# Norm sums at another step, a key product in two column groups, and another order before the second attention

### What is the reference?

```python
def pool_mla_mixer(u, u_ctx, ctx_out, ang, in_w, pool_w, pool_scale, q_norm, q_up, kv_norm, kv_up, out_w):
    proj = u @ in_w
    kv_c_in = u_ctx @ in_w[:, kv0:]
    k_c, v_c = mla_keys_values(kv_c_in, kv_norm, kv_up, None)
    k_l, v_l = mla_keys_values(proj[..., kv0:], kv_norm, kv_up, ang)   # 32 rotated key columns, shared by 8 heads
    q_l = mla_queries(proj[..., POOL_W:kv0], q_norm, q_up, ang)
    o_l = blocked_attend(q_l, jnp.concatenate([k_c, k_l], axis=1), jnp.concatenate([v_c, v_l], axis=1))
    y_l = jnp.concatenate([multiscale_pool(proj[..., :POOL_W], pool_w, pool_scale),
                           o_l.reshape(b, n, MLA_HEADS * V_HEAD)], axis=-1) @ out_w
```

### Which lines change?

It does three things. The first of the two sums of squares in norm_sums, and the one in the end of down1, stand at step 10 in place of 4. The matmuls of krope alternate between tokens and context, whose results go to partitions 0 to 31 and 32 to 63 of the bank, and ScalarE moves the result out in two instructions. In the attention's first part qrot stands before vm on TensorE and VectorE; the pooled means go to POOLP's place in place of t4, without a wait for the rotated queries; and poolo stands behind the first two scores.

```diff
@@ -505,6 +505,8 @@
     for h in range(MH + 2):
         if h < MH:
             out += [("mla_scores", 2 * h), ("mla_scores", 2 * h + 1)]
+        if h == 0:
+            out += [("poolo", 0), ("poolo", 1)]
         if 1 <= h <= MH:
             out += [("mla_turn", 2 * h - 2), ("mla_turn", 2 * h - 1)]
         if h >= 2:
@@ -533,8 +535,8 @@
 
     out += [("poolp", 0), ("poolp", 1), ("qlat", 0), ("kvlat", 0), ("kvlat", 1), ("krope", 0)]
     out += [("qssq", 0), ("kvssq", 0), ("krot", 0)]
-    out += [("qh", j) for j in range(4)] + [("knope", j) for j in range(MH // 2)] + [("vm", j) for j in range(4)]
-    out += [("qrot", j) for j in range(4)] + [("poold", 0), ("poold", 1), ("poolo", 0), ("poolo", 1)]
+    out += [("qh", j) for j in range(4)] + [("knope", j) for j in range(MH // 2)] + [("qrot", j) for j in range(4)]
+    out += [("vm", j) for j in range(4)] + [("poold", 0), ("poold", 1)]
     out += mla_order()
     out += [("mixout", 0), ("mixout", 1), ("mean_first", 0), ("mixout", 2), ("ssq_first", 8), ("mixout", 3)]
     out += [("mean", 0), ("ssq", 8)] + ffn_products(2, False, 4) + [("mean", 1), ("ssq", 9)]
@@ -686,6 +688,7 @@
         HCX = feat(region(2))
         CTX = feat(region(3))
         POOLP = R[:, 0:1024].rearrange("p (a n) -> p a n", a=2)
+        POOLED = POOLP
         QL = feat(R[:, 1024:1536])
         KVL = R[:, 1536:2560].rearrange("p (a n) -> p a n", a=2)
         KM = region(1, 2).rearrange("p (h n) -> p h n", n=512)
@@ -1008,7 +1011,7 @@
 
             def norm_sums(n, half, count):
                 name = "ssq" if half else "ssq_first"
-                return {4: lambda: half_sum(name, n, half, count), 32: lambda: half_sum(name, n + 1, half, count + 1)}
+                return {10: lambda: half_sum(name, n, half, count), 32: lambda: half_sum(name, n + 1, half, count + 1)}
 
             def pair_down(tag, j):
                 b = bank(f"down{tag}", j)
@@ -1357,7 +1360,7 @@
             mod_sum()
             mod_sum()
             feed_forward(1, 12, 24)
-            split_end("down1", 2, HID, FT, {4: lambda: half_sum("ssq_first", 7, 0, 13)})
+            split_end("down1", 2, HID, FT, {10: lambda: half_sum("ssq_first", 7, 0, 13)})
 
 
             wp = tiles(32, hold=True)
@@ -1384,10 +1387,10 @@
             release()
             wkr = tiles(2)
             b = bank("krope")
-            for part, src in enumerate((H, HCX)):
-                for k in range(KT):
-                    mm(b[0:ROPE, part * T:(part + 1) * T], wkr[:, k * ROPE:(k + 1) * ROPE], src[:, k, :], k == 0, k == KT - 1,
-                       "product_ready" if part and k == KT - 1 else None)
+            for k in range(KT):
+                for part, src in enumerate((H, HCX)):
+                    mm(b[part * ROPE:(part + 1) * ROPE, part * T:(part + 1) * T], wkr[:, k * ROPE:(k + 1) * ROPE], src[:, k, :],
+                       k == 0, k == KT - 1, "product_ready" if part and k == KT - 1 else None)
             b = bank("qssq")
             eng.wait_ge(s.sem("lat_sq"), 1)
             for k in range(2):
@@ -1415,14 +1418,14 @@
                         at = (2 * (2 * j + i) + k) * NOPE
                         mm(b[i * NOPE:(i + 1) * NOPE, :], wkn[:, at:at + NOPE], KVL[:, k, :], k == 0, k == 1,
                            "product_ready" if i and k else None)
+            for j in range(4):
+                eng.wait_ge(*drained("qh", j))
+                mm(bank("qrot", j)[0:96, :], const("mla_r", 96), QM[0:96, 2 * j:2 * j + 2, :], signal="product_ready")
             for kt in range(4):
                 b = bank("vm", kt)
                 for k in range(2):
                     mm(b, KVL[:, k, kt * P:(kt + 1) * P], wvm[:, k * 512:(k + 1) * 512], k == 0, k == 1,
                        "product_ready" if k else None)
-            for j in range(4):
-                eng.wait_ge(*drained("qh", j))
-                mm(bank("qrot", j)[0:96, :], const("mla_r", 96), QM[0:96, 2 * j:2 * j + 2, :], signal="product_ready")
             eng.wait_ge(*drained("poolp", 1))
             eng.wait_ge(s.sem("pool_table"), 16)
             for j in range(2):
@@ -1432,16 +1435,14 @@
                         g = 2 * j + i
                         mm(b[:, i * T:(i + 1) * T], POOLP[:, a, g * P:(g + 1) * P], POOLM[:, a, g, :], a == 0, a == 1,
                            "product_ready" if i and a else None)
-            for j in range(2):
-                b = bank("poolo", j)
-                eng.wait_ge(*drained("poold", j))
-                for i in range(2):
-                    mm(b[:, i * T:(i + 1) * T], tiles(), t4[:, j, i * T:(i + 1) * T],
-                       signal="product_ready" if i else None)
-            state["tile"] += 14
             for name, u in mla_order():
                 b = bank(name, u)
-                if name == "mla_scores":
+                if name == "poolo":
+                    eng.wait_ge(*drained("poold", 1))
+                    for i in range(2):
+                        mm(b[:, i * T:(i + 1) * T], tiles(), POOLED[:, u, i * T:(i + 1) * T],
+                           signal="product_ready" if i else None)
+                elif name == "mla_scores":
                     h, a = u // 2, u % 2
                     if u == 0:
                         eng.wait_ge(s.sem("k_filled"), MH)
@@ -1461,7 +1462,7 @@
                             mm(b[a * VH:(a + 1) * VH, 0:P], VM[:, kt, u * VH:(u + 1) * VH],
                                mla_pt[:, (2 * u + a) % 4, kt * P:(kt + 1) * P], kt == 0, kt == 3,
                                "product_ready" if a and kt == 3 else None)
-            eng.wait_ge(*drained("poolo", 1))
+            state["tile"] += 14
             eng.wait_ge(*drained("mla_value", MH - 1))
             split_end("mixout", 0, MIXM, KT, mean_sums(0, 0, 15))
             feed_forward(2, 4, 48)
@@ -1897,7 +1898,9 @@
                 f(KVL[:, m, :], b).then_inc(own.frees("kvlat", m), 1)
             eng.wait_ge(product_ready, made("krope"))
             b = bank_of("krope")
-            f(kr_raw[0:ROPE, :], b[0:ROPE, :]).then_inc(own.frees("krope"), 1)
+            for part in range(2):
+                ins = f(kr_raw[0:ROPE, part * T:(part + 1) * T], b[part * ROPE:(part + 1) * ROPE, part * T:(part + 1) * T])
+            ins.then_inc(own.frees("krope"), 1)
             eng.wait_ge(product_ready, made("qssq"))
             b = bank_of("qssq")
             f(rstd[:, 0:T], b[:, 0:T], ACT.Sqrt, scale=1.0 / 256, bias=eps_rms).then_inc(own.frees("qssq"), 1)
@@ -1918,21 +1921,18 @@
             eng.wait_ge(s.sem("kr_roped"), 1)
             for h in range(MH):
                 f(KM[NOPE:NOPE + ROPE, h, :], kr_raw[0:ROPE, :]).then_inc(own.up("k_filled"), 1)
-            eng.wait_ge(s.sem("q_roped"), 4)
+            eng.wait_ge(product_ready, made("poold", 1))
             for j in range(2):
-                eng.wait_ge(product_ready, made("poold", j))
                 b = bank_of("poold", j)
-                f(t4[:, j, :], b).then_inc(own.frees("poold", j), 1)
-            for j in range(2):
-                eng.wait_ge(product_ready, made("poolo", j))
-                b = bank_of("poolo", j)
-                for i in range(2):
-                    ins = f(MIXM[:, 2 * j + i, :], b[:, i * T:(i + 1) * T], scale=vec("pool_scale", 2 * j + i))
-                ins.then_inc(own.frees("poolo", j), 1)
+                f(POOLED[:, j, :], b).then_inc(own.frees("poold", j), 1)
             for name, u in mla_order():
                 eng.wait_ge(product_ready, made(name, u))
                 b = bank_of(name, u)
-                if name == "mla_scores":
+                if name == "poolo":
+                    for i in range(2):
+                        ins = f(MIXM[:, 2 * u + i, :], b[:, i * T:(i + 1) * T], scale=vec("pool_scale", 2 * u + i))
+                    ins.then_inc(own.frees("poolo", u), 1)
+                elif name == "mla_scores":
                     eng.wait_ge(s.sem("mla_shifted"), u + 1)
                     f(t4[:, u % 4, :], b, ACT.Exp, scale=96 ** -0.5, bias=mstat[:, u, 0:1],
                            accum_out=mstat[:, u, 1:2]).then_inc(own.frees(name, u), 1)
@@ -2559,10 +2559,6 @@
             tt(kr, kr, const("kr_cos", ROPE)).then_inc(own.up("dve_step"), 1)
             eng.wait_ge(own.sem, own.value)
             tt(kr, kr, kr_tmp[0:ROPE, 0:T], ALU.add).then_inc(own.up("kr_roped"), 1)
-            for kt in range(4):
-                eng.wait_ge(product_ready, made("vm", kt))
-                b = bank_of("vm", kt)
-                eng.tensor_copy(VM[:, kt, :], b).then_inc(own.frees("vm", kt), 1)
             for j in range(4):
                 eng.wait_ge(product_ready, made("qrot", j))
                 b = feat(bank_of("qrot", j))[0:96]
@@ -2574,6 +2570,10 @@
                 eng.wait_ge(own.sem, own.value)
                 tt(qs, qs, tmp, ALU.add).then_inc(own.up("q_roped"), 1)
                 eng.wait_ge(own.sem, own.value)
+            for kt in range(4):
```

(3 more changed lines are left out.)

### What did one profiled run look like?

The page is one execution under the profiler, slowest core; times in us unless marked ns, Lnnn a source line. Parts: engine busy times, 40 slices in busy tenths (PEclk is TensorE's granted clock), DMA queues, the critical chain, the costliest instruction groups (busy, mean ns, idle before and its releaser), DMA issues.

```text
span 2370.3 us, 38586 instructions
## 1 busy us (share of the span) xinstructions
PE 2274.8 (96%) x16936; PEld 1698.3 (72%) x16936; DVE 751.0 (32%) x1533; ACT 393.3 (17%) x921; POOL 0.2 (0%) x4
## 2 busy tenths in 40 slices
PE   6999999999999999999999999899999899999985
PEld 5876798889898888669889877656555355544463
DVE  3667246633357641244210354400010000100002
ACT  2315330002021003253000210300000000000001
POOL 0000000000000000000000000000000000000000
PEclk9999999999999999999999999799999999999998
DMA  9861138863668774216632530799999999999985
GB/s 409 355 284 72 45 134 323 294 234 142 274 260 316 288 287 157 89 36 250 239 142 107 195 142 12 285 420 419 419 420 421 420 420 419 420 420 422 376 327 221
DMA packets 69285, 646.91 MB, mean 273 GB/s; under 512 B 7680, under 2 KB 7680, under 8 KB 8064
## 3 DMA queue, kind: packets, MB, share of 16 engines
q1 hardware_dynamic: 68256, 637.73, 67.4%
q10 hardware_dynamic: 864, 6.74, 0.8%
HBM read 643.38 MB, written 1.05 MB: 272 GB/s over the span
## 4 chain that ended last, share of the span: by engine, by line
PE 84%; SPq 5%; DMA 4%; DVE 4%; ACT 2%; issue 1%; ACTq 0%; DVEq 0%
PE psum L840 57%; PE psum L1197 25%; SPq L804 5%; DMA ring<-in_stream 3%; DVE arena L2048 2%; DMA arena<-in_stream 1%; PE psum L844 1%; ACT arena L1599 1%; PE psum L1078 1%; DVE arena L2054 0%; DVE TMP L2048 0%; ACT TMP L1599 0%; DVE small L2051 0%; DVE TMP L2051 0%; DVE rstd L2317 0%
## 5 line engine op out<-in xcount | busy, mean ns | idle before, releaser
L840 PE MATMUL psum<-arena,ring 128*128 128x256 f32 (+3 forms) x7056 | 1171.8, 329 | 4.4 <-DVE arena L2048 2.0
L840 PEld LDWEIGHTS psum<-arena,ring 128*128 128x128 f32 (+2 forms) x7056 | 1059.5, 191 | 109.3 <-issue 10.8
L1197 PE MATMUL psum<-ring,arena 128*64 128x256 f32 (+2 forms) x4208 | 367.0, 340 | 12.2 <-DMA ring<-in_stream 8.0
L1197 PEld LDWEIGHTS psum<-ring,arena 128*64 128x64 f32 (+2 forms) x4208 | 229.7, 127 | 147.1 <-issue 72.3
L2048 DVE TENSOR_TENSOR TMP<-TMP,psum 128x256 f32<-128x256 f32 (+3 forms) x56 | 26.4, 471 | 626.7 <-ACT TMP L1599 626.7
L2054 DVE SCALAR_TENSOR_TENSOR stage_acc<-ring,mod_cols,stage_acc 128x512 f32<-128x512 f32 x273 | 205.3, 752 | 9.7
L1197 PE MATMUL psum<-ring,consts_sb 128*64 128x512 f32 (+2 forms) x1048 | 185.3, 518 | 9.3 <-DMA ring<-in_stream 9.2
L1599 ACT ACTIVATE TMP<-psum 128x256 f32<-128x256 f32 (+4 forms) x74 | 34.4, 466 | 743.5 <-PE psum L1197 569.6
L1197 PEld LDWEIGHTS psum<-ring,consts_sb 128*64 128x64 f32 (+2 forms) x1048 | 60.5, 131 | 112.6 <-issue 88.2
L1599 ACT ACTIVATE arena<-psum 128x512 f32<-128x512 f32 (+5 forms) x134 | 64.4, 506 | 367.5 <-PE psum L840 229.6
L2048 DVE TENSOR_TENSOR arena<-arena 128x512 f32<-128x512 f32 (+2 forms) x87 | 51.3, 598 | 123.4 <-ACT arena L1599 121.7
(11 more groups left out here) (205 smaller groups left out, 1346.1 us busy)
## 6 DMA issues: line engine op xcount, KB each, us to landing
ring<-in_stream SPq DMA_DIRECT2D x135, 2048.0 KB, 8.5
ring<-in_stream SPq DMA_DIRECT2D x251, 1024.0 KB, 25.8
arena<-in_stream SPq DMA_DIRECT2D x51, 1024.0 KB, 26.3
stage_acc<-in_stream SPq DMA_DIRECT2D x17, 1024.0 KB, 26.3
R<-in_stream SPq DMA_DIRECT2D x17, 1024.0 KB, 25.9
arena<-in_tables ACTq DMA_DIRECT2D x2, 1024.0 KB, 4.9
R<-in_tables ACTq DMA_DIRECT2D x1, 1536.0 KB, 6.2
consts_sb<-in_consts SPq DMA_DIRECT2D x1, 1182.0 KB, 42.1
```

Of the source, the lines that this page charges most:

```text
L840: ins = eng.matmul(out, lhsT, rhs, start=start, stop=stop)
L1197: ins = eng.matmul(out, lhsT, rhs, start=start, stop=stop)
```

### What were the times without the change?

| what | value |
|---|---|
| median of 3 runs | 2374.01 us (2372.2 to 2374.73) |
| profiled execution: span | 2370.3 us |
| TensorE matmul busy | 2274.8 us (96%) |
| VectorE busy, ScalarE busy | 751.0 us (32%), 393.3 us (17%) |
| mean granted TensorE clock | 0.986 |
| granted TensorE clock from 1007.7 to 1011.2, 1011.2 to 1014.7, 1014.7 to 1020 and 1020 to 1049 us | 0.88, 0.50, 0.77, 1.00 |
| second attention: latent products to the last head's values | about 940 to 1049 us |
| mean DMA | 273 GB/s; about 420 GB/s in the experts' stage, from about 1540 us |

### What did the forecast say?

TensorE, busy 96% of the span, was taken to bound the kernel. Key product 3.3, order 7.3 and norm sums 1.1 us sum to 11.7 us less, so 2362.3 us, range 2357.0 to 2366.5 us.

### Faster or slower?

The kernel needs nearly the same time, 0.49% less.

| what | before | after |
|---|---|---|
| median | 2374.01 us (5 runs, 2372.0 to 2374.73) | 2360.73 us (5 runs, 2360.57 to 2363.05) |
| ratio | | 0.9951, 95% interval 0.994 to 0.9962 |
| profiled execution: span | 2370.3 us | 2358.7 us |
| TensorE matmul busy | 2274.8 us | 2269.0 us |
| latent products and krope | 27.91 us | 24.46 us |

The last row of the table covers all that the change touches, and it is 12.8 us shorter.

A forecast was written before the change was run, and what follows sets the result against it.

The forecast's parts named there:

- The key product in two column groups: In krope's 32 instructions: pairs in two column groups overlap, so 3.7 us in place of 7.0, 3.3 us less.
- The order: Second attention's first part: rotations start 7 us earlier, nothing holds the scores, poolo fills the softmax's delay; 7.3 us less.
- I leave 0.5 for a new gap: Second attention: 0.5 us held back from the 7.8 us of gaps and low clock, leaving 7.3 us less.
- The clock: Behind TensorE's 3.40 us idle before poolo: granted clock 0.50; gaps and low clock together sum to 7.8 us.
- two terms for the clock: Second attention: poolo's 8 instructions took 3.75 us instead of 1.75, the first four scores 4.81 instead of 3.5.
- The norm sums: First sum's 1.14 us wait moves to the second sum in six places; only down1 keeps about 1.1 us.
- The later stages: Stages behind the changed parts: should just start earlier; no gain or loss of their own was put in the sum.

### Why was the prediction right, and which of its terms was off?

The main cause of the measured outcome is the new order in the second attention's first part (the rotation ahead of the values, the pooled means evicted without a wait for the rotated queries, the pooling product behind the first two scores): put alone on the kernel before, it made the stretch from the product ahead of the first of the norms in question to the end of the attention 8.14 us shorter. The shared key product gave 3.50 us (lost again when it alone was put back), and the moved sums 1.21 us. Together that is 12.85 us, the change itself cut this stretch by 12.82 us, and the medians differ by 13.28 us. Forecast were 11.7 us and 2362.3 us, and 2360.73 us were measured.

- **The key product in two column groups** was put at 3.7 us instead of 7.0, so 3.3 us less. The latent products fell from 27.91 to 24.46 us, which leaves 3.5 us for the key product. Two matmuls with the same weights and different inputs, whose results lie in partitions 0 to 31 and 32 to 63, ran in the time of one, and the idle 1.01 us before the query heads stayed the same, so ScalarE's second eviction was hidden as forecast. The Trainium skill, TensorEngine Tiling (Array Packing), section Theoretical Speedup, puts the most to be had at four times for a dimension of 32 or less. Two groups of 32 are in use here, and the trace shows two times (7.0 us became 3.5).
- **The order** was put at 7.3 us and measured 8.14. The costs that were to vanish did: TensorE had waited 3.40 us for pooled means that ScalarE evicted only after all rotations, the granted clock was 0.50 from 1010.4 us until about 1017, and 1.10 us were idle before the first transposes. The step that missed is the term "I leave 0.5 for a new gap": no new gap came, since two scores, the pooling product and two scores more, 5.2 us of work, covered the softmax's first delay, and the rest of the attention gave 0.3 us more than the gaps summed. With the pooling product put ahead of the scores, the stretch from the first query heads' product to the first product after the attention was 65.11 us against 61.86, with idle times of 1.27 and 1.36 us: its place is worth 3.25 us, and the rest of the order 4.93. The forecast gave that rest to the rotations alone, which start 7 us earlier. The order also drops ScalarE's wait for the rotated queries, and no run separates the two. An estimate from the rows (the pooled means' eviction and the pooling product moved up to where they follow their product, at 1009.05 us in place of 1011.18, with the clock kept at 1.00) gives 4.8 us to the dropped wait alone.
- **The clock** was counted as a cost beside the gap, and that held. In the kernel before with eight throw-away matmuls in the gap, which remove no wait, that stretch was 2.7 us shorter (67.33 us against 70.04) and the granted clock was 1.00 from the gap through the first scores. The forecast's two terms for the clock make 3.3 us (2.0 and 1.3); the run saved 3.0 us there and gave 0.3 us back in a longer wait before the first transposes.
- **The norm sums** were put at 1.1 us because the wait would move from the first sum to the second, and they gave 1.21 us: putting the sums back made the changed kernel's stretch that much longer. In the six places with two sums the first sums had 6.21 us of idle time before, and the second sums have 6.48 us after, so the wait came back whole. In the first feed-forward's last product, the first sum waited 1.14 us before and the second followed 6.82 us later without idle; after, the first did not wait and the second followed 6.79 us later, 1.23 us of it idle. The distance is set by what ScalarE and VectorE do between the sums (a root, a reciprocal, scaling, adding, squaring and two adds), not by TensorE. Here, as in one other of the six places, the first of these was not even held up by the first sum: the root came at 546.58 us before and at 546.47 after, right behind a table load of 1.28 us that started ahead of the sum. The Trainium skill, ScalarE: Activation LUTs, section What ACT_TABLE_LOAD costs, has about 1283 ns for the load, and the trace agrees with its 1.28 us. Only down1, with a single sum in its half, kept its 1.07 us of idle time as a gain.
- **The proof of the moved wait** is the kernel with the second sum six steps later as well: its second sums wait for nothing, the stretch falls by 7.54 us more, and the kernel takes 2352.23 us (ratio to before 0.9914, interval 0.9898 to 0.9931). So most of what moving the first sums could give was still waiting at the second sums, 22 steps of work further on.
- **The later stages** just started earlier, as forecast: from the end of the attention to the end the profiled executions took 1320.6 us before and 1321.9 after, among 1320.1 to 1322.7 over all eight kernels. The 0.46 us between the medians' difference and the stretch's is within that spread and is put down to nothing.

### What carries over to other kernels?

When a wait in the middle of a dense stretch is covered by moving its consumer back, look at the next consumer of the same chain: if it stood without idle time, it was on the limit, and the wait moves there unless it is moved by as many steps. Price a gap of TensorE together with the clock behind it (here 3.40 us of gap cost 2.7 us more), and fill a wait that can't be removed with work that is due anyway, as the pooling product here between the first scores. Before work is moved, look whether the wait is there only because two results share one place: here the pooled means waited for the rotation to be done with t4, and by the estimate another place for them was worth nearly all that it gave together with the earlier rotation.

### What did the runs show of the hardware?

In the kernel before, the clock fell inside a gap, not at its end: it was 0.99 from 1007.7 to 1010.4 us while TensorE stood still, and 0.50, the lower of its two levels (1.2 in place of 2.4 GHz), from there. TensorE worked again from 1011.18 us, and the clock was still 0.50 from 1016 to 1017 us, 0.92 from 1017 to 1018 and 1.00 behind that. Shorter gaps of 1.27 and 1.36 us, with 5.4 us of work between them, left it at 1.00 in the kernel with the pooling product ahead of the scores (stretch, its length, busy time of PE, PEld, DVE, ACT and POOL with counts, PEclk, DMA share, GB/s):

```profile
1003.00:1016.00 13.00, 10.14 (x44) 5.63 (x44) 6.78 (x19) 8.20 (x18) 0.00 (x0) 1.00 0.45 161
```

In the first attention the clock differed between executions of the same instructions. The same view shows the changed kernel, and then the kernel with the sums put back, which alters nothing before 300 us.

```profile
190.00:214.00 24.00, 19.85 (x166) 13.70 (x166) 17.82 (x69) 14.40 (x48) 0.00 (x0) 0.93 0.24 88
```

```profile
190.00:214.00 24.00, 20.99 (x120) 15.04 (x117) 14.21 (x52) 10.54 (x35) 0.00 (x0) 0.64 0.24 88
```

At a mean of 0.64 TensorE got through 120 instructions where it did 166 at 0.93, and the product behind the first attention began 4.8 us later (269.96 against 265.13 us). Differences of a few microseconds between whole executions of this kernel are therefore not evidence by themselves.
